# Part of the late conditioning sections summed by VectorE, turned probabilities copied by ScalarE, and another order of loads around attention

**Profiler page.** How to read it: one execution, slowest core, us unless ns; L and a number is a source line. 1 busy time by engine, 2 the same in 40 slices (tenths; PEclk the granted TensorE clock), 3 DMA queues, 4 the chain that set the end, 5 groups by cost and what they waited for, 6 DMA issues and landing times.

```text
span 1597.0 us, 15305 instructions
## 1 busy us (share of the span) xinstructions
PE 1441.7 (90%) x5897; PEld 593.9 (37%) x5897; DVE 433.9 (27%) x851; ACT 230.0 (14%) x469; POOL 71.1 (4%) x151
## 2 busy tenths in 40 slices
PE   4997999997999999898889999996999998898996
PEld 2553555553433332232323444453433322323322
DVE  2113567334021121121112332535112111111113
ACT  3223333111101010010002111220100101000001
POOL 1000000000000000000000300000000000000001
PEclk9999999998999999999999999997999999999999
DMA  9729652029999999999999202207899999999995
GB/s 349 283 105 369 224 211 106 14 101 412 420 421 421 421 421 422 421 422 422 421 422 386 92 0 106 104 27 291 354 386 421 421 421 422 422 422 421 421 421 211
DMA packets 95345, 501.39 MB, mean 314 GB/s; under 512 B 7560, under 2 KB 8607, under 8 KB 46014
## 3 DMA queue, kind: packets, MB, share of 16 engines
q1 hardware_dynamic: 88064, 485.22, 74.8%
q0 software_dynamic: 2304, 8.39, 1.4%
q10 hardware_dynamic: 4926, 7.04, 1.2%
HBM read 494.32 MB, written 6.31 MB: 313 GB/s over the span
## 4 chain that ended last, share of the span: by engine, by line
PE 57%; DMA 35%; DVE 5%; issue 1%; ACT 1%; ACTq 1%; POOL 0%; POOLq 0%; DVEq 0%; SPq 0%
PE PS L986 20%; DMA ring<-in_exp_wd_dram 17%; DMA ring<-in_exp_wu_dram 16%; PE PS L780 7%; PE PS L698 4%; PE PS L647 3%; PE PS L812 3%; PE PS L617 3%; PE PS L1000 3%; PE PS L854 2%; PE PS L629 2%; PE PS L654 1%; PE PS L875 1%; PE PS L795 1%; DMA ring<-in_ada_w_dram 1%
## 5 line engine op out<-in xcount | busy, mean ns | idle before, releaser
L986 PE MATMUL PS<-ring,arena 128*64 128x512 f32 x2976 | 674.3, 600 | 55.4 <-DMA ring<-in_exp_wg_dram 19.6
L986 PEld LDWEIGHTS PS<-ring,arena 128*64 128x64 f32 x2976 | 216.0, 137 | 495.0 <-issue 370.6
L1648 DVE TENSOR_TENSOR x<-x,PS 128x512 f32<-128x512 f32 x128 | 87.9, 687 | 471.7 <-PE PS L1000 471.7
L1000 PE MATMUL PS<-arena 128*128 128x512 f32 x256 | 141.5, 641 | 3.7 <-DVE arena L1675 3.2
L780 PE MATMUL PS<-ring,hT 128*128 128x512 f32 x256 | 115.0, 605 | 0.0
L1294 ACT ACTIVATE arena<-PS 128x512 f32<-128x512 f32 x32 | 17.4, 594 | 469.0 <-PE PS L986 469.0
L1675 DVE SCALAR_TENSOR_TENSOR arena<-PS,arena,g_row 128x512 f32<-128x512 f32 x32 | 22.6, 746 | 227.5 <-PE PS L986 227.5
L1000 PEld LDWEIGHTS PS<-arena 128*128 128x128 f32 x256 | 38.3, 188 | 105.1 <-issue 96.9
L617 PE MATMUL PS<-ident,arena 128*128 128x128 f32 (+5 forms) x393 | 54.3, 278 | 24.4 <-DVE arena L1666 18.0
L629 PE MATMUL PS<-ring,cond 128*32 128x512 f32 x384 | 52.8, 683 | 21.3 <-DMA ring<-in_ada_w_dram 20.7
L780 PEld LDWEIGHTS PS<-ring,hT 128*128 128x128 f32 x256 | 49.2, 194 | 61.0 <-issue 61.0
(11 more groups left out here) (172 smaller groups left out, 1020.6 us busy)
## 6 DMA issues: line engine op xcount, KB each, us to landing
ring<-in_exp_wg_dram SPq DMA_DIRECT2D x64, 2048.0 KB, 22.8
ring<-in_exp_wd_dram SPq DMA_DIRECT2D x62, 2048.0 KB, 26.1
ring<-in_exp_wu_dram SPq DMA_DIRECT2D x60, 2048.0 KB, 25.9
ring<-in_ada_w_dram SPq DMA_DIRECT2D x24, 2048.0 KB, 11.8
ring<-in_conv_w_pw_dram SPq DMA_DIRECT2D x6, 2048.0 KB, 20.5
ring<-in_mix_w_out_dram SPq DMA_DIRECT2D x2, 2048.0 KB, 10.0
xn_rows<-xn ACTq DMA_DIRECT2D x8, 512.0 KB, 4.7
arena<-in_exp_wu_dram SPq DMA_DIRECT2D x2, 2048.0 KB, 21.0
```

The source lines that it names most:

```text
L986: last = nc.tensor.matmul(PS[64 * e:64 * e + 64, bank + half, :], lhs[:, k, 64 * e:64 * e + 64], w[e][kk][:, half * N:(half + 1) * N], sta ...
L1000: nc.tensor.matmul(PS[:, 6 + i % 2, :], hot[:, (i // 2) * 128:(i // 2 + 1) * 128], y_rows[:, (i % 2) * N:(i % 2 + 1) * N], start=True, sto ...
L1648: v.tensor_tensor(part, part, PS[:, 6 + i % 2, :], ALU.add).then_inc(scat_added, 1)
```

**Starting point.**

- time, median of 3 runs: 1594.43 us (1590.89 to 1596.54)
- the profiled execution's own time: 1598.6 us
- its span in the profile: 1597.0 us
- TensorE busy over the span: 1441.7 us (90%)
- VectorE, ScalarE busy: 433.9 us (27%), 230.0 us (14%)
- chain that ended last: PE 57%, DMA 35%, DVE 5%
- granted TensorE clock, mean: 0.974 of full speed

**Task.**

```python
for l in range(DEPTH):                                   # 2 layers
    m = jax.nn.silu(c) @ ada_w[l] + ada_b[l]             # (1, 6 * 1024)
    sh1, sc1, g1, sh2, sc2, g2 = jnp.split(m, 6, axis=-1)
    if even:
        mc = jax.nn.silu(c_ctx) @ ada_w[l] + ada_b[l]    # the context's, only csh1 and csc1 are used
        ...
        attn = latent_attention(q, k, v, k_c, v_c)       # 8 heads, 512 queries, 768 keys
        y = jnp.concatenate([pool, attn], axis=-1) @ mix_w_out[i]
    else:
        y = conformer_conv(h, *conv_args)
    x = x + g1 * y
    h2 = modulate(rms_norm(x, norm2_g[l]), sh2, sc2)
    x = x + g2 * expert_choice_moe(h2, ...)              # 16 experts of 64 tokens, 3 x 4 MB of weights each
```

**Modification.** VectorE forms the second 512 columns of each late section itself: eight passes `acc = w * cond + acc` over the slot's 128x512 slices, in two groups of four placed after the maximum of query tile 1. TensorE keeps the first block, and both halves are then transposed and summed over all 128 columns (`late_total`); for this `cond` holds each value once, with zeros beside it. The `turned` copies move from VectorE to ScalarE. The loads of the output product's weights and of sections 10 and 11 stand behind all late sections in SyncE's order.

```diff
@@ -469,8 +470,10 @@
                     sp.wait_ge(moe_used, ORDER[before][1] + 1)
                 elif ORDER[before][0] == "moe1":
                     sp.wait_ge(moe_used, MOE_GRANULES + ORDER[before][1] + 1)
-                elif ORDER[before][0] == "late":
-                    sp.wait_ge(late_filled, 2 * LATE)
+                elif ORDER[before] == ("late", 0):
+                    sp.wait_ge(late_filled, LATE)
+                elif ORDER[before] == ("late", 1):
+                    sp.wait_ge(late_sum, K8 * LATE)
                 else:
                     sp.wait_ge(filled, last_use(before) + 1)
 
@@ -520,11 +523,6 @@
             for b in range(2):
                 slot_free(G_LATE + b)
                 sp.dma_start(late_slot(b), ada_blocks(0)[EARLY, b, :, :, :]).then_inc(slot_in[(G_LATE + b) % SLOTS], 16)
-            for h in range(2):
-                g = G_MIXOUT + h
-                load(g, [(slot(g).rearrange("p (k n) -> p k n", k=4),
-                          mix_w_out[0, h * N:(h + 1) * N, :].rearrange("(k p) n -> p k n", p=128))])
-
             def load_quarter(l, j, q, dst, arrived):
 
                 w = (exp_wg, exp_wu, exp_wd)[q // 4]
@@ -564,19 +562,27 @@
                         sp.wait_ge(moe_used, j * 12 + (MOE_GRANULES * l + ORDER[g - SLOTS][1] + 1 - 24))
                     load_quarter(l, j, q, slot(g), slot_in[g % SLOTS])
 
-            for b in range(2 * (EARLY + LATE), 2 * SECTIONS - 2):
-                load_ada(b)
 
             for b in range(2):
-                sp.wait_ge(late_filled, b + 1)
+                if b:
+                    sp.wait_ge(late_sum, K8)
+                else:
+                    sp.wait_ge(late_filled, 1)
                 sp.dma_start(late_slot(b), ada_blocks(0)[EARLY + 1, b, :, :, :])\
                   .then_inc(slot_in[(G_LATE + b) % SLOTS], 16)
             with sp.Fori(0, LATE - 2, 1) as s:
                 for b in range(2):
-                    sp.wait_ge(late_filled, 2 * s + (b + 3))
+                    if b:
+                        sp.wait_ge(late_sum, K8 * s + 2 * K8)
+                    else:
+                        sp.wait_ge(late_filled, s + 2)
                     sp.dma_start(late_slot(b), ada_blocks(1)[s, b, :, :, :])\
                       .then_inc(slot_in[(G_LATE + b) % SLOTS], 16)
-            for b in range(2 * SECTIONS - 2, 2 * SECTIONS):
+            for h in range(2):
+                g = G_MIXOUT + h
+                load(g, [(slot(g).rearrange("p (k n) -> p k n", k=4),
+                          mix_w_out[0, h * N:(h + 1) * N, :].rearrange("(k p) n -> p k n", p=128))])
+            for b in range(2 * (EARLY + LATE), 2 * SECTIONS):
                 load_ada(b)
             load_pair(0, 0)
             load_pair(0, 1)
@@ -877,35 +883,32 @@
                                                 start=k == 0, stop=k == KT - 1)
                 last.then_inc(o_ready, 1)
 
-            def late_block(h, b):
-
-                g = G_LATE + b
+            def late_block(h):
+
+                g = G_LATE
                 pe.wait_ge(slot_in[g % SLOTS], arrivals(g) - 16 * (LATE - 1) + 16 * h)
-                if b == 0:
-                    pe.wait_ge(q_nope_done, h + 1)
-                    pe.wait_ge(q_rope_done, h + 1)
-                else:
-                    pe.wait_ge(late_rows, 2 * h + 1)
+                pe.wait_ge(late_cond, 1)
+                pe.wait_ge(q_nope_done, h + 1)
+                pe.wait_ge(q_rope_done, h + 1)
                 ada_block(slot(g).rearrange("p (k n) -> p k n", k=K8), 7).then_inc(late_filled, 1)
 
             def late_turn(h, half):
                 if half:
                     pe.wait_ge(late_summed, h + 1)
                 else:
-                    pe.wait_ge(late_rows, 2 * h + 2)
+                    pe.wait_ge(late_rows, h + 1)
+                    pe.wait_ge(late_sum, K8 * h + K8)
                 ada_turn(7, half).then_inc(late_turned, 1)
 
             def head(h, odd, first, more, late):
                 if not first:
                     turn(h - 1, 2)
                 if late:
-                    late_block(h, 0)
+                    late_block(h)
                 score(h, odd, 0)
                 score(h, odd, 1)
                 if not first:
                     turn(h - 1, 3)
-                if late:
-                    late_block(h, 1)
                 score(h, odd, 2)
                 if not first:
                     weigh(h - 1, 1 - odd)
@@ -1178,9 +1181,9 @@
                 if kind == "affT":
                     save_rows(l, T - 1)
             act_e.wait_ge(cond_in, 32)
+            act_e.wait_ge(cond_cleared, 1)
             for v in range(2):
-                sc.activation(cond[:, :, 16 * v:16 * v + 16], cond_raw[:, v, :].unsqueeze(2).to_broadcast([128, K8, 16]),
-                              ACT.Silu).then_inc(cond_ready, 1)
+                sc.activation(cond[:, :, 16 * v:16 * v + 1], cond_raw[:, v, :].unsqueeze(2), ACT.Silu).then_inc(cond_ready, 1)
             for l in range(2):
                 act_e.dma_start(ada_bias[:, l, :, :], ada_b[l, :].rearrange("(s p k) -> p s k", s=6, k=K8))\
                   .then_inc(small_in, 16)
@@ -1232,24 +1235,33 @@
                                          PS[64 * i:64 * i + VD, 6, 0:256], ACT.Copy)
                 last.then_inc(o_done, 1)
 
-            def late_rows_out(h, b):
-                act_e.wait_ge(late_filled, 2 * h + b + 1)
-                sc.activation(ada_rows[:, b, :], PS[:, 7, :], ACT.Copy).then_inc(late_rows, 1)
+            def late_rows_out(h):
+                act_e.wait_ge(late_filled, h + 1)
+                sc.activation(ada_rows[:, 0, :], PS[:, 7, :], ACT.Copy).then_inc(late_rows, 1)
+
+            def turned(h, qt):
+                act_e.wait_ge(pT_ready, 4 * h + qt + 1)
+                if not (isinstance(h, int) and h == 0):
+                    act_e.wait_ge(o_ready, h)
+                sc.activation(pT[:, qt, :], PS[:, 4:6, :].rearrange("p a b -> p (a b)")[:, 0:768], ACT.Copy)\
+                  .then_inc(pT_drained, 1)
 
             def head(j, odd, first, more, late):
                 h = 2 * j + odd
                 for qt in range(T):
                     if late and qt == 0:
-                        late_rows_out(h, 0)
+                        late_rows_out(h)
                     act_e.wait_ge(bias_ready, 4 * h + qt + 1)
                     if not (first and qt < 2):
                         act_e.wait_ge(pT_ready, 4 * h + qt - 1)
                     sc.activation(exps[:, qt % 2, :], S[qt % 2][:, 0:768], ACT.Exp, bias=biases[:, qt:qt + 1],
                                   scale=SCALE, accum_out=sums[:, qt:qt + 1]).then_inc(exp_done, 1)
-                    if late and qt == 1:
-                        late_rows_out(h, 1)
+                    if qt < 2 and not first:
+                        turned(h - 1, qt + 2)
                     if qt == 2 and not first:
                         output(*((j, 0) if odd else (j - 1, 1)))
+                    if qt >= 2:
+                        turned(h, qt - 2)
                 if more:
                     queries(h + 1)
 
@@ -1269,6 +1281,8 @@
             with act_e.Fori(1, HEADS // 2 - 1, 1) as j:
                 two_heads(j)
             two_heads(HEADS // 2 - 1, more=False)
+            for qt in (2, 3):
+                turned(HEADS - 1, qt)
             output(HEADS // 2 - 1, 1)
             act_e.wait_ge(late_added, LATE)
             save_gate(0, 5)
@@ -1348,10 +1362,11 @@
                 parts = B.rearrange("p (k i v c) -> p v k i c", k=4, i=4, v=2)[:, :, :, :, 0]
                 return v.tensor_reduce(section_cols(n)[:, :, 4 * half:4 * half + 4], parts, AX.X, ALU.add)
 
-            def section_bias(n):
-
-                return v.tensor_tensor(section_cols(n), section_cols(n),
-                                       bias_flat[:, bass.ds(n * K8, K8)].unsqueeze(1).to_broadcast([128, 2, K8]), ALU.add)
+            def section_bias(n, samples=2):
+
+                part = section_cols(n)[:, 0:samples, :]
+                return v.tensor_tensor(part, part, bias_flat[:, bass.ds(n * K8, K8)].unsqueeze(1)
+                                       .to_broadcast([128, samples, K8]), ALU.add)
 
             def residual(l, t, half, B):
 
@@ -1554,6 +1569,7 @@
                     return
                 last.then_inc(drained_v, 1)
 
+            v.memset(cond[:, :, :], 0.0).then_inc(cond_cleared, 1)
             v.memset(ones[:, :], 1.0).then_inc(ones_set, 1)
             v.memset(minus_half[:, :], -0.5).then_inc(ones_set, 1)
             for n in range(OPENING):
@@ -1576,11 +1592,22 @@
                     dve.wait_ge(scores_ready, 4 * h)
                 v.tensor_tensor(qT[64:128, :], PS[64:128, 7, :], rope_q[64:128, :], ALU.mult).then_inc(q_rope_done, 1)
 
-            def turned(h, qt):
-                dve.wait_ge(pT_ready, 4 * h + qt + 1)
-                if not (isinstance(h, int) and h == 0):
-                    dve.wait_ge(o_ready, h)
```

(35 more changed lines are left out.)

**Outcome.** The kernel now needs 0.87% more time.

The changed kernel takes 1608.03 us (median of 4 runs, 1605.94 to 1610.22); the kernel before took 1594.6 us in the same comparison. The ratio is 1.0087, 95% interval 1.0063 to 1.0111: slower by 13.4 us. The profiled execution took 1609.14 us (span 1607.5), against 1598.6 (span 1597.0) before; the profiled run of before was itself 4 us above its median, so the two traces differ by 10.5 us and not by 13.4.

A forecast was written before the change was run, and what follows sets the result against it. It took TensorE as attention's bound, with short waits on the score, maximum, exponential, transpose chain. Terms +9.5, +4.5, +6 and -8.2 summed to +11.8 us; it said 1604 us, a little under the sum, range 1595 to 1611.

The forecast's parts named there:

- heads 1 to 5: Attention's late heads 1 to 5: late copies of transposed probabilities were to add 1.9 us in each, +9.5 us.
- head 0: Attention's head 0: with no weighting to cover them, VectorE's products were to delay first division and section's turn, +4.5 us.
- heads 6 and 7: Attention's last two heads: they lose nothing on TensorE but get the late copies, about +3 us each, +6.
- order of loads: Queue order: the 6.19 us wait for section 1's weights and the slow block behind it were to go, -8.2 us.
- its waits erred on the late side: Reason given for predicting 1604 us, a little under the sum: the placing of the waits errs late.
- tile 3 some 2 us late: In attention, block 3 was to start near 225.4, some 2 us late behind ScalarE's copy, eating the removed block.
- the 0.9 priced: ScalarE's copy of transposed probabilities in attention was reckoned at about 0.9 us.
- 0.65 us late instead of 1.1: In attention, the weighting was to start about 1.1 us later, block 3's copy standing behind the second exponential.
- twice 2.9 were priced: VectorE's eight products per head were priced at 0.692 us a pass, 2.9 us for four.
- The way to the other side: Copies overlap better, each late head keeps 1 us of its removed block: 1587 us with queue gain; faster by over 0.3%: 0.14.
- Routing and experts only shift: Behind attention, routing and experts, whose weights stream at 421 GB/s, were only to shift.

**Why the prediction was right, and where its terms were off.**

The prediction said slower, 1604 us within 1595 to 1611, from a sum of +11.8 us; measured were 1608.03 us, +13.4. The lengths of the eight heads in the traces before and after give +10.4 and show the terms one by one, heads 0 to 5 against the kernel that has only the new order of loads:

| term | predicted | by the traces |
|---|---|---|
| heads 1 to 5 | +9.5 | +6.6 |
| head 0 | +4.5 | +5.5 |
| heads 6 and 7 | +6 | +6.2 |
| order of loads | -8.2 | -8.0 |

So its reasons held in the main, and one term was too large by 2.9 us. That 1604 lies so near 1608 is partly luck: some 3 us of the 13.4 lie outside these lengths. The prediction also went 2 us below its sum because its waits erred on the late side; in heads 1 to 5 they did, but the time came out above the sum.

**The main cause is where the copies of turned probabilities stand; in heads 1 to 5 VectorE's products stand level with them.** On VectorE the copy of tile 2 of the previous head ran at once. On ScalarE it stands behind the new head's first exponential, which waits for that head's first maximum; the transposition of tile 3 waits for the copy because there is one buffer of turned probabilities. Moving the copies alone, with everything else as before, took 1615.4 us against 1594.8: +20.6 us, more than the whole change. By the lengths of the heads in its trace the copies alone cost 16.8 us (161.8 against 145.0 for all eight). The prediction had tile 3 some 2 us late: in head 4 it starts 6.55 us after the conditioning block, before 4.54, with a wait of 1.85 us in front of it (1.76 to 1.85 in every head but the first). Heads 6 and 7, which have no conditioning section, went from 25.49 to 31.69 us, +6.2 for a predicted +6, and back to 25.50 when the copies were put back on VectorE in the changed kernel.

**Putting the copies back does not undo the cost of the late heads.** That kernel, with the products and the copies both on VectorE, took 1612.3 us, no less than the changed kernel's 1608.0. The copy of tile 3 then stands behind four products, and the weighting waits 3.1 us for it in each of heads 1 to 5. By the lengths of all eight heads the products on VectorE alone, with the new order of loads, cost 24.5 us (161.5 against 137.0); products and copies together cost 18.4. So either part costs 17 to 25 us by itself, and the two together no more than one of them. Of the 24.5, 6.2 are weightings that ran at a lower clock in heads 1 to 4; without these this kernel and the changed one are level.

**The order of loads gives back 7.1 us.** The prediction said 8.2, for the wait of 6.19 us for section 1's weights and the slow products behind it. The block alone makes 7.9 (3.64 us for 1.92); the score behind it, 3.16 for 2.85, makes the rest. The new order alone took 1587.7 us; its trace has neither wait nor slow block, and heads 0 and 1 are together 8.0 us shorter.

**Taking a block off TensorE and giving it to VectorE is worth nothing on top of the other two parts.** By the medians 13.4 = 20.6 - 7.1 - 0.1: the swap changes 0.1 us, with some 5 us of uncertainty from three intervals; by the lengths of all heads in the traces it is 10.38 = 16.84 - 7.99 + 1.53. So nothing came of six blocks of 1.9 us removed from TensorE: heads 2 to 5 are 0.8 us shorter each than with the copies alone, and head 0 takes that back. In head 0, where no weighting stands between to cover them, the products delay the first division by four passes and the section's turn by eight: 20.60 us against 15.05 with the new order of loads alone, +5.5 for a predicted +4.5. In heads 1 to 5 they hide behind the copies, nearly exactly. Leaving out seven of eight products alone took 1600.6 us, with 6.2 of the 7.4 us from head 0; copying tile 2 ahead of the first exponential alone took 1604.2 us, and only heads 6 and 7 were shorter, by 3.0 us; both together took 1588.9 us, 19.2 us under the changed kernel where the single gains sum to 11.2. Even then heads 0 to 5 take only 2.6 us less than with the new order of loads alone (108.9 against 111.5), though 11.5 us of blocks are gone; over all eight heads TensorE then still waits 6.2 us for ScalarE's copies and 3.5 us for its exponentials. The prediction had only the copies on the path of heads 1 to 5. It did not see that the products run level with them, so that mending the copies alone would have shown the other chain.

**The size of a late head was overrated.** Predicted were +1.9 us in each of heads 1 to 5; against the new order of loads alone, heads 2 to 5 are 1.35 us longer each (40.57 against 37.87 for two) and head 1 1.2. The copy on ScalarE took 0.80 us and not the 0.9 priced, and it comes up several times in a head; the weighting starts 7.4 us after the first score, before 6.8, so 0.65 us late instead of 1.1. A cost that it had no term for goes the other way: the wider sums on VectorE (0.69 us instead of 0.19) make the transposes of the section's second half wait 0.24 to 0.28 us in each of heads 1 to 5, where they had not waited. The Trainium skill's page "ScalarE: Activation LUTs", section on the cost of a table load, has 186 ns plus 0.833 ns an element for an activation with immediate scale and bias, which is an estimate of 0.83 us for 768; the trace's 0.804 is close. The two-source products took 0.751 us and not 0.692, but the first product, of one source, only 0.49, so that eight took 5.9 us where twice 2.9 were priced (four times 0.692 is 2.8).

**The way to the other side did not add up.** The prediction named 1587 us for the case that each late head keeps 1 us of its removed block. With its own other terms, +4.5 for head 0, +6 for heads 6 and 7 and -8.2 for the loads, 1 us less in each of heads 1 to 5 gives 1591.7; it comes near 1587 only if head 0 gains 1 us too instead of losing 4.5. Heads 1 to 5 kept nothing of their block: against the new order of loads alone all five got longer, by 1.2 to 1.35 us.

**Head 0 has a second cost that was not priced.** Waiting twice for VectorE, TensorE was granted a lower clock. Busy times and granted clock of the changed kernel in head 0:

```profile
148.00:151.50 3.50, 0.87 (x6) 0.64 (x6) 3.36 (x6) 0.00 (x0) 0.00 (x0) 0.96 0.18 68
151.50:154.80 3.30, 2.97 (x8) 1.93 (x9) 2.50 (x6) 1.69 (x3) 0.00 (x0) 0.52 0.47 121
```

The columns are stretch and length, then busy us and instructions of PE, PEld, DVE, ACT and POOL, then the granted clock, DMA share and GB/s. After a stretch with TensorE busy 0.87 of 3.5 us the next ran at 0.52, the 1.2 GHz level: the section's turn took 1.09 us instead of 0.60 and a score 2.41 instead of 1.46, 1.4 us together, where the prediction's +4.5 lacks 1.0.

**Routing and experts only shift**, as predicted. The first product of the output projection starts 11.3 us later in the trace (294.65 against 283.36), the first load of expert weights behind it also 11.3 us later (361.55 against 350.25), and the trace ends 10.5 us later. The medians differ by 13.4 us; the other 3 us have no place in the traces, and the profiled runs differ by 10.5 us themselves: that of the kernel before lay 4 us above its median, that of the changed kernel 1 us. The start of attention also moved between traces of kernels with the same opening, from 136.95 to 140.01 us among the changed kernel's variants, so differences of 2 us between two single traces are not read as effects of a change, and the lengths of heads are.

**What to carry to other kernels.**

Before a copy is moved to an idle engine, look at what already stands in that engine's order: a copy of 0.8 us, moved alone from the head of one engine's line to a place behind an exponential that waits for the next head's work, cost 2 to 3 us a head here, and the engine's busy share of 14% said nothing of it. The place on the old engine has to be looked at too: with four products put ahead of it there, the copy was late again. When an edit that removes a visible wait gives less than the wait, look for a second chain that ends at the same moment and take both away in one run; here the two alone gave 3.8 and 7.4 us, together 19.2. Parts of a change with different mechanisms are worth timing apart: the new order of loads alone is 7 us faster than the kernel before, and it was hidden under a cost three times as large.

**What the runs showed of the hardware.**

TensorE's granted clock fell after waits of 2 to 3 us, not only after the wait of 6.19 us for weights. In head 0 of the changed kernel it was 0.52, the 1.2 GHz level, behind two waits of 2.2 us. With the copies back on VectorE in the changed kernel, each of heads 1 to 5 had one wait of 3.1 to 3.2 us before the weighting, and in heads 1 to 4 the weighting behind it took 4.11 to 4.50 us instead of 2.81; in head 3 the granted clock was 0.54 from 215.7 to 218.6 us. In head 5 a wait of 3.08 us came with no fall: the weighting took 2.81. Waits of 1.76 to 1.85 us, one in each of heads 1 to 7 of the changed kernel, left the clock at 1.00.

The Trainium skill's page "TensorE: Matmul & The Clock Gate", part 1, says that the clock gate follows how busy the array has been of late, between 1.2 and 2.4 GHz, and runs free of the kernel's start. The traces agree in both levels (1.00 and about 0.5 of full speed), and the heads that had the same wait with and without a fall fit a gate that is not tied to the kernel; no run here tests that by itself.
